# A recurrence's first tiles and states loaded in the stage before it, two clears moved to another engine, and the last stores of that stage awaited later

## The edit

`early_delta` makes the recurrence's buffers for four tiles, the parameter rows, the sample states and the last 640 columns of the attention's result ahead of both stages, with the semaphores that go with them. SyncE issues the rows, tiles 0 to 2 and the sample states in the attention, after its second piece is stored. The clear of the sample states moves to GpSimd in the attention, after the masks and before the four weight copies; the clears of the other two buffers move to GpSimd in the recurrence, between the squares of tile 1 and the first masks of tile 0. The attention's end waits for its first three stores; the last prompt piece and the sample's are awaited at the end of the recurrence.

```diff
+DELTA_SLOTS, MIX_LAST = 4, 512
+def early_delta(nc, ctx, masks):
+    shapes = {"convT": [P, DELTA_SLOTS, CONV_CHUNKS, P], "zba": [P, DELTA_SLOTS, ZBA_W], "s_state": [P, DEC_B, B_HEADS // 2, P],
+              "a_log": [P, B_HEADS], "dt_bias": [P, B_HEADS], "norm_w": [P, HD],
+              "mix_last": [P, A_GROUP, MIX_LAST + DEC_B * DEC_T]}
+    E = {n: masks.enter_context(nc.sbuf_tensor(f"d_{n}", s, F32)) for n, s in shapes.items()}
...
+def load_delta_tile(sp, E, n, tokens, S):
+    b = n % DELTA_SLOTS
+    sp.dma_start(E["convT"][:, b], S["convT"][:, :, tokens].rearrange("f p t -> p f t")).then_inc(E["tile_loaded"][b], 16)
+    sp.dma_start(E["zba"][:, b], S["zba"][tokens, :]).then_inc(E["tile_loaded"][b], 16)
...
 # stage_window, SyncE
-            for i in range(1, PIECES):
-                store(i)
+            store(1)
+            for row in ("a_log", "dt_bias", "norm_w"):
+                sp.dma_start(E[row][:], row_broadcast(IN[f"b_{row}"])).then_inc(E["rows_loaded"], 16)
+            load_delta_tile(sp, E, 0, new, S)
+            for n in (1, 2):
+                load_delta_tile(sp, E, n, slice((n - 1) * P, n * P), S)
+            sp.wait_ge(s["s_state_blank"], 1)
+            for hh in range(2):
...
+                sp.dma_start(E["s_state"][r].rearrange("p b j v -> p (b j) v")[:, :, r], src).then_inc(E["s_state_loaded"], 16)
+            store(2)
+            sp.wait_ge(s["moved"], 16 * (5 + DEC_B))
+            store(3)
+            sp.wait_ge(s["mix_stored"], 16 * (PIECES - 1))
             sp.wait_ge(s["s_mix_copied"], 1)
-            sp.dma_start(S["mixT"][0:G, :, new].rearrange("g p t -> p g t"), mix[:, :, new]).then_inc(s["mix_stored"], 16)
-            sp.wait_ge(s["moved"], 16 * (5 + DEC_B))
-            sp.wait_ge(s["mix_stored"], 16 * (PIECES + 1))
+            sp.dma_start(S["mixT"][0:G, :, new].rearrange("g p t -> p g t"), mix_last[:, :, PIECE:]).then_inc(E["mix_stored"], 16)
 # stage_window, GpSimd
             build_delta_masks(pool, M)
+            pool.memset(E["s_state"][:], 0.0).then_inc(s["s_state_blank"], 1)
             for n in range(4):
                 copy_first_part(pool, n, w_sums, IN, S)
...
 # stage_delta, SyncE
-            load(0)
-            sp.wait_ge(loaded[0], 32)
-            load(1)
-            sp.wait_ge(loaded[1], 32)
-            load(2)
-            sp.wait_ge(s["blank_ready"], 1)
-            for hh in range(2):
...
-                sp.dma_start(s_state[r].rearrange("p b j v -> p (b j) v")[:, :, r], src).then_inc(s["s_state_loaded"], 16)
             load(3)
...
             sp.wait_ge(s["mix_stored"], 16 * TILES)
+            sp.wait_ge(E["mix_stored"], 32)
 # stage_delta, GpSimd
-            for row, src in ((a_log, "b_a_log"), (dt_bias, "b_dt_bias"), (norm_w, "b_norm_w")):
-                pool.dma_start(row[:], row_broadcast(IN[src])).then_inc(s["rows_loaded"], 16)
...
             square(1)
+            for t in (s_wT, s_qT):
+                last = pool.memset(t[:], 0.0)
+            last.then_inc(s["blank_ready"], 1)
             first_masks(0)
 # stage_delta, ScalarE, wT_copied
                 if sample(n):
+                    act.wait_ge(s["blank_ready"], 1)
 # stage_delta, VectorE
             scale_kv(0)
-            for t in (s_state, s_wT, s_qT):
-                last = dve.memset(t[:], 0.0)
-            last.then_inc(s["blank_ready"], 1)
             matrices(0, 0)
```

More of the change, by code:

```diff
@@ L1804, in add_second_part, with stage_window @@
     pool.dma_start(total[rows], second[rows], accum_op=ALU.add, max_dma_last_dim=4 * D_FF // 2).then_inc(w_sums["added"], 16)
-def stage_window(nc, K, M, w_sums, IN, OUT, S):
+DELTA_SLOTS, MIX_LAST = 4, 512
[4 more added lines that the diff above has]
+    E = {n: masks.enter_context(nc.sbuf_tensor(f"d_{n}", s, F32)) for n, s in shapes.items()}
+    E["tile_loaded"] = [signal(nc, ctx, "early_delta", f"tile_loaded{b}") for b in range(DELTA_SLOTS)]
+    for n in ("rows_loaded", "s_state_loaded", "mix_stored"):
+        E[n] = signal(nc, ctx, "early_delta", n)
+    return E
+def load_delta_tile(sp, E, n, tokens, S):
+    b = n % DELTA_SLOTS
+    sp.dma_start(E["convT"][:, b], S["convT"][:, :, tokens].rearrange("f p t -> p f t")).then_inc(E["tile_loaded"][b], 16)
+    sp.dma_start(E["zba"][:, b], S["zba"][tokens, :]).then_inc(E["tile_loaded"][b], 16)
+def stage_window(nc, K, M, E, w_sums, IN, OUT, S):
     TILES, PIECE = SEQ // P, 512
@@ L1825, in stage_window @@
         restT = sb("probs_restT", [P, 2, G, P])
-        mix = sb("mixA", [P, G, TOKENS])
+        mix, mix_last = sb("mixA", [P, G, SEQ - MIX_LAST]), E["mix_last"]
         sink = sb("sink_rows", [P, A_HEADS])
@@ L1845, in stage_window @@
                              "s_bias_ready s_exps_done s_p_ready s_turned s_copied_dve s_copied_act s_out_done s_mix_copied "
-                             "rows_ps rows_ready moved mix_stored")
+                             "rows_ps rows_ready moved mix_stored s_state_blank")
         loaded = [signal(nc, ctx, "window", f"qkv_loaded{i}") for i in range(PIECES)]
@@ L1884, in store @@
                 sp.wait_ge(s["mix_copied"], (i + 1) * PER)
-                sp.dma_start(S["mixT"][0:G, :, at].rearrange("g p t -> p g t"), mix[:, :, at]).then_inc(s["mix_stored"], 16)
+                src, done = (mix[:, :, at], s["mix_stored"]) if i < PIECES - 1 else (mix_last[:, :, 0:PIECE], E["mix_stored"])
+                sp.dma_start(S["mixT"][0:G, :, at].rearrange("g p t -> p g t"), src).then_inc(done, 16)
             store(0)
@@ L1890, in _ @@
                 sp.dma_start(rows(OUT["s_a_k"])[b, keep:, :], ak_rows[b * DEC_T:(b + 1) * DEC_T, 1]).then_inc(s["moved"], 16)
-            for i in range(1, PIECES):
-                store(i)
+            store(1)
[6 more added lines that the diff above has]
+            for hh in range(2):
+                r = slice(hh * C, (hh + 1) * C)
+                src = IN["state_b_ssm"][0].rearrange("b (j a) k v -> a k (b j) v", a=2)[hh]
+                sp.dma_start(E["s_state"][r].rearrange("p b j v -> p (b j) v")[:, :, r], src).then_inc(E["s_state_loaded"], 16)
[3 more added lines that the diff above has]
+            sp.wait_ge(s["mix_stored"], 16 * (PIECES - 1))
             sp.wait_ge(s["s_mix_copied"], 1)
-            sp.dma_start(S["mixT"][0:G, :, new].rearrange("g p t -> p g t"), mix[:, :, new]).then_inc(s["mix_stored"], 16)
-            sp.wait_ge(s["moved"], 16 * (5 + DEC_B))
-            sp.wait_ge(s["mix_stored"], 16 * (PIECES + 1))
+            sp.dma_start(S["mixT"][0:G, :, new].rearrange("g p t -> p g t"), mix_last[:, :, PIECE:]).then_inc(E["mix_stored"], 16)
         @block.gpsimd
@@ L2064, in copy_out @@
                 act.wait_ge(s["out_done"], t + 1)
-                act.activation(mix[:, :, t * P:(t + 1) * P], ps_O[:, 0:G * P].rearrange("d (g q) -> d g q", g=G), ACT.Identity
+                at = t * P - (SEQ - MIX_LAST)
+                act.activation(mix_last[:, :, at:at + P] if at >= 0 else mix[:, :, t * P:(t + 1) * P], ps_O[:, 0:G * P].rearrange("d (g q) -> d g q", g=G), ACT.Identity
                                ).then_inc(s["mix_copied"], 1)
@@ L2179, in _ @@
             dve.wait_ge(s["s_out_done"], 2)
-            dve.tensor_copy(mix[:, :, new].rearrange("d g (b t) -> d g b t", b=DEC_B),
+            dve.tensor_copy(mix_last[:, :, PIECE:].rearrange("d g (b t) -> d g b t", b=DEC_B),
                             ps_O[:].rearrange("d (b x) -> d b x", b=DEC_B)[:, :, 0:G * DEC_T].rearrange(
@@ L2771, in build_delta_masks, with stage_delta @@
     pool.drain()
-def stage_delta(nc, K, M, first_group, w_sums, IN, OUT, S):
+def stage_delta(nc, K, M, E, first_group, w_sums, IN, OUT, S):
     TILES = SEQ // P + 1
@@ L2793, in stage_delta @@
         sb_r = lambda name, shape: ctx.enter_context(nc.sbuf_tensor(name, shape, F32R))
-        chT = sb("d_convT", [P, SLOTS, CONV_CHUNKS, P])
-        zba = sb("d_zba", [P, SLOTS, ZBA_W])
+        chT, zba, s_state = E["convT"], E["zba"], E["s_state"]
         squares = sb("d_squares", [P, H, P])
@@ L2821, in stage_delta @@
         mix = sb("d_mix", [P, J, P])
-        s_state, s_faded = sb("d_s_state", [P, DEC_B, J, P]), sb("d_s_faded", [P, DEC_B, J, P])
+        s_faded = sb("d_s_faded", [P, DEC_B, J, P])
         s_wT, s_qT = sb("d_s_wT", [P, DEC_B, J, P]), sb("d_s_qT", [P, DEC_B, J, P])
@@ L2828, in stage_delta @@
         eps = sb("d_eps", [P, 1])
-        a_log, dt_bias, norm_w = sb("d_a_log", [P, H]), sb("d_dt_bias", [P, H]), sb("d_norm_w", [P, HD])
+        a_log, dt_bias, norm_w = E["a_log"], E["dt_bias"], E["norm_w"]
         ps_P, ps_U, ps_V, ps_Y = (ps(f"ps_d_{n}", [P, 512]) for n in ("prepared", "update", "v", "LX"))
@@ L2833, in stage_delta @@
         SS, GC, SEQ_SUM = 0, 2 * H, 4 * H
-        s = signals(nc, ctx, "delta", "rows_loaded blank_ready a_log_exp halves_ready masks_ready "
+        s = signals(nc, ctx, "delta", "blank_ready a_log_exp halves_ready masks_ready "
```

(35 more changed lines are left out.)

## The computation

```python
oa = swa_prompt(aq, ak, av, a_sinks)          # A: banded attention (samples: swa_cached)
bconv, new_bconv = causal_dwconv(bqkv, b_conv_c, b_conv_w)
bq, bk, bv = jnp.split(jax.nn.silu(bconv), 3, axis=-1)      # then q and k normed to length 1
beta = jax.nn.sigmoid(bb)
gdec = -jnp.exp(b_a_log) * jax.nn.softplus(ba + b_dt_bias)
ob, new_ssm = gated_delta(bq, bk, bv, gdec, beta, b_ssm_c, CHUNK if prompt else t)
ob = ob * lax.rsqrt(jnp.mean(ob * ob, -1, keepdims=True) + RMS_EPS) * b_norm_w
ob = (ob * jax.nn.silu(bz)).reshape(b, t, B_W)
...                                            # C: stick-breaking attention
mix = jnp.concatenate([oa, ob, oc], axis=-1) @ w_out

# in gated_delta, for each chunk of each head
v_new = u_i - w_i @ s
o = (q_i * jnp.exp(gc_i)) @ s + a_i @ v_new
s = s * jnp.exp(g_last) + (k_i * jnp.exp(g_last - gc_i)).T @ v_new
```

## Where the time went without the edit

| what | value |
| --- | --- |
| median of three runs (lowest to highest) | 3431.31 us (3429.79 to 3431.88) |
| the profiled execution: time, span | 3431.84 us, 3430.2 us |
| busy over the span: TensorE, VectorE, ScalarE, GpSimd | 93%, 65%, 44%, 18% |
| last tiles and samples of the attention, 735 to 826 us: TensorE busy, granted clock, DMA share | 84.79 of 91 us, 0.99, 0.83 |
| across the barrier, 826 to 842 us | 6.50 of 16 us, 0.71, 0.69 |
| recurrence, 842 to 858 us | 6.62 of 16 us, 0.50, 0.52 |
| recurrence, 858 to 880 us | 10.87 of 22 us, 0.50, 0.40 |
| recurrence, 880 to 900 us | 14.33 of 20 us, 0.84, 0.40 |
| recurrence, 900 to 930 us | 27.56 of 30 us, 0.85, 0.36 |

### Profiler output for the unedited kernel

The page is one execution under the profiler, slowest core; times in us unless marked ns, Lnnn a source line. Parts: engine busy times, 40 slices in busy tenths (PEclk is TensorE's granted clock), DMA queues, the critical chain, the costliest instruction groups (busy, mean ns, idle before and its releaser), DMA issues. The chain is left out here.

```text
span 3430.2 us, 65776 instructions
## 1 busy us (share of the span) xinstructions
PE 3187.6 (93%) x26023; PEld 2830.6 (83%) x26023; DVE 2216.2 (65%) x3349; ACT 1510.0 (44%) x2844; POOL 624.6 (18%) x811
## 2 busy tenths in 40 slices
PE   5999999967799998999899699999999999999996
PEld 3999999955688886666688699999999998888885
DVE  4556556755355544666677777787787775576677
ACT  2434444444244444666433344454454444444454
POOL 1000000030366654100011222122212221000000
PEclk8999999988799999999999899999999999999999
DMA  7577766768335343533466354444444445676675
GB/s 273 169 226 229 206 186 196 203 191 289 63 88 122 88 99 83 175 129 125 145 180 203 107 178 137 137 147 147 127 136 137 138 146 213 200 244 193 227 253 195
DMA packets 639810, 576.99 MB, mean 168 GB/s; under 512 B 69227, under 2 KB 552794, under 8 KB 639218
## 3 DMA queue, kind: packets, MB, share of 16 engines
q1 hardware_dynamic: 598460, 458.77, 43.8%
q0 software_dynamic: 19840, 94.23, 9.6%
q10 hardware_dynamic: 21216, 19.93, 1.8%
HBM read 472.22 MB, written 147.79 MB: 181 GB/s over the span
## 5 line engine op out<-in xcount | busy, mean ns | idle before, releaser
L1338 PE MATMUL ps_products<-up_x_high,up_w_high 128*128 128x364 f32 (+1 forms) x1848 | 612.1, 331 | 25.5 <-DVE early_mixT L1465 12.8
L1342 PE MATMUL ps_products<-up_x_high,up_w_low 128*128 128x364 f32 (+1 forms) x1848 | 609.2, 330 | 0.0
L1340 PE MATMUL ps_products<-up_x_low,up_w_high 128*128 128x364 f32 (+1 forms) x1848 | 609.2, 330 | 0.0
L1338 PEld LDWEIGHTS ps_products<-up_x_high,up_w_high 128*128 128x128 f32 x1848 | 350.5, 190 | 31.7 <-issue 23.3
L1340 PEld LDWEIGHTS ps_products<-up_x_low,up_w_high 128*128 128x128 f32 x1848 | 350.9, 190 | 0.0
L1342 PEld LDWEIGHTS ps_products<-up_x_high,up_w_low 128*128 128x128 f32 x1848 | 350.0, 189 | 0.0
L1671 PE MATMUL ps_down<-w_down_high,hidden_high 128*128 128x512 f32 x748 | 293.0, 392 | 8.6 <-DVE hidden_low L1707 8.5
L1671 PE MATMUL ps_down<-w_down_high,hidden_low 128*128 128x512 f32 x748 | 291.4, 390 | 0.0
L1671 PE MATMUL ps_down<-w_down_low,hidden_high 128*128 128x512 f32 x748 | 291.4, 390 | 0.0
L452 PE MATMUL ps_feature<-hT_high,w_in_high 128*128 128x384 f32 (+1 forms) x816 | 271.8, 333 | 9.5 <-DVE hT_low L626 8.4
L1685 ACT ACTIVATE w_down_high<-early_w_chunk 128x512 fp32r<-128x512 f32 x220 | 139.2, 633 | 289.8 <-PE ps_down L1671 242.7
(11 more groups left out here) (466 smaller groups left out, 6927.9 us busy)
## 6 DMA issues: line engine op xcount, KB each, us to landing
early_w_chunk<-in_w_down SPq DMA_DIRECT2D x220, 256.0 KB, 2.9
w_in_ring<-in_w_in SPq DMA_DIRECT2D x84, 512.0 KB, 4.3
early_w_chunk<-scratch_hidden SPq DMA_DIRECT2D x132, 256.0 KB, 3.5
w_ada_ring<-in_w_ada SPq DMA_DIRECT2D x48, 512.0 KB, 5.8
first_group<-scratch_w_row_sums SPq DMA_DIRECT2D x66, 256.0 KB, 3.1
first_group<-in_w_gate SPq DMA_DIRECT2D x66, 256.0 KB, 4.1
first_group<-scratch_w_col_sums SPq DMA_DIRECT2D x33, 512.0 KB, 6.6
up_w_raw<-scratch_w_row_sums SPq DMA_DIRECT2D x66, 256.0 KB, 3.4
```

What stands on the lines that cost most here:

```text
L1338: pe.matmul(out, w_high[:, i, cols], x_high[:, i, k, 0:n], start=(k == 0 and i not in (M6, M7)), stop=False, skip_group_check=True)
L1340: pe.matmul(out, w_high[:, i, cols], x_low[:, i, k, 0:n], start=False, stop=False, skip_group_check=True)
L1342: last = pe.matmul(out, w_low[:, i, cols], x_high[:, i, k, 0:n], start=False, stop=(k == HALF_K - 1), skip_group_check=True)
```

## Forecast, written ahead of the run

The prediction took TensorE to fill the stages on both sides and to wait for three things between them. Gains of 5.0, 4.7 and 4.5 us sum to 14.2 us, giving 3417 us, range 3411 to 3424.

## Timing with the edit

Change in run time: +0.15%.

The changed kernel takes 3436.29 us (median of 17 runs, 3431.67 to 3438.07); the kernel before, run beside it, 3429.86 us (17 runs, 3424.93 to 3435.12). The ratio on record is 1.0015, with a 95% interval of 1.0008 to 1.0021 (it is not the quotient of the two medians, which is 1.0019): 3 to 7 us slower, where 14 us less were forecast. Measured once more beside the kernel before, at a later time, the same changed kernel came out at 3431.15 us against 3432.53 us, ratio 0.9997 (0.9987 to 1.0007). So the two intervals together leave anything from 0.1% faster to 0.2% slower, and neither holds the forecast 0.4% faster.

The account below looks back on a forecast made before the run.

Parts of the forecast that it names:

- The early loads add 3 MB to nearly full DMA queues: Loads moved into the attention: they delay the weight copies, which nobody reads before 890 us, so the 14.2 us gain survives.
- The three stores still awaited are old enough by then: At the attention's end: its first three stores, still awaited, would not hold the recurrence's start near 835.2 us.
- The attention's end: Barrier before the recurrence: with the sample's store no longer awaited, the recurrence begins near 835.2, not 840.13 us; 5.0 us gained.
- The opening: Recurrence's start: with rows and tile present, GpSimd's tile 0 work starts 1.2 us in, not 5.9; 4.7 us gained.
- the clears: Tile 0 in the recurrence: VectorE takes the first half's products without waiting behind clears, now on GpSimd; 4.5 us gained.
- What follows starts as much earlier: After the recurrence's opening: TensorE is busy 367.32 of 387 us from 960 to 1347 us, so the 14.2 us gain survives.
- The rival, a clock kept at half: TensorE's stretch to 930 us: another rhythm of gaps keeps half clock, 28 us more, giving 3445 us; slower had chance 0.03.

## Afterwards

### Why the prediction was wrong

The cause of the measured outcome: the loads that the change puts into the attention stop SyncE, the engine that issues them, and the attention's own stores stand behind them in its program. With the four weight copies of 5632 KB running, issuing three tiles' loads held SyncE from 787.0 to 844.8 us; the store of the third piece came at 847.9, the last at 854.75 instead of 833.13, and the recurrence began 20.0 us after the start of the attention's last copy instead of 7.6 (this gap is the stage's end). That loss, 12.4 us in one pair of traces and 9.8 in another, pays back all that the shorter opening and the moved clears give, 9.9 and 9.8 us. Two runs show it. With the loads put back behind the barrier the gap was 6.4 us and the kernel took 3422.65 us, ratio to the kernel before 0.9994 (0.9985 to 1.0004). With the loads left early but the weight copies issued after the barrier, the same issues took 0.4 to 3.6 us each and the gap was 2.6 us; that kernel took 3467.85 us for another reason, a drain of 57.44 us on GpSimd.

- "The early loads add 3 MB to nearly full DMA queues, which delays the weight copies, but nobody reads those before 890 us": this step failed. It counted bytes and asked only who reads the copies. The delay fell on the small side: the first tile's channels landed in 53.8 us, not 4.3, and the engine that issues could not go on.
- "The three stores still awaited are old enough by then": false, since the third was issued only at 847.9. Even with one tile loaded early, 3423.28 us, it came at 817.2, landed at 842.5 and held the barrier: a gap of 8.1 us.
- The attention's end, forecast as 5.0 us gained and measured as 12.4 lost: wrong also without the early loads. The prediction took the sample's store, landing at 838.4, for the only thing that ended late. But GpSimd's fourth weight copy lands at 837.7 in the same trace, and a barrier waits for it too: with the stores awaited late and no early load, the stage began at 838.16, 1.7 us after that copy's landing at 836.5, though SyncE had been free since 832.8. In each of the eleven traces the next stage begins 1.6 to 1.7 us after whichever comes last: an awaited store's landing, the fourth copy's, or SyncE's last issue. So no more than 0.7 us was to be had in this trace of the kernel before, 1.3 and 1.8 in two others. With the copies out of the attention the gap shrank to 2.6 us.
- The opening, 4.7 us, and the clears, 4.5 us: right. From the stage's start to the first inverse of tile 0 it took 22.2 us instead of 32.1; with the clears moved but the loads behind the barrier it took 26.9, so 5.2 us are the clears' and 4.7 the opening's. The change moves three clears, one of them into the attention. GpSimd's clear of 3072 columns took 2.66 us, not up to 3.5, so the two ended at 876.9, just as the second half's matrices were formed.
- "What follows starts as much earlier": so it is within what the traces can tell. The stretch from the first inverse to the next stage took 488.4 and 487.6 us in one pair, 487.1 and 481.7 in the other.
- The rival, a clock kept at half: not seen as a cause. The changed kernel's granted clock was 0.67 from 880 to 900 us and 0.77 to 930, where before had 0.84 and 0.85, but it had entered this part 6.7 us later, and the stretch behind the first inverse was no longer than before.

Why so few bytes take so long is shown in part, by the packets that the changed kernel's two queues moved: q0 has the weight copies, q1 what SyncE issues (packets, MB, share of 16 engines). From 804 to 816 us, then from 824 to 836 us:

```profile
q0 software_dynamic: 84, 3.66, 94.5%
q1 hardware_dynamic: 84, 0.02, 0.7%
```

```profile
q0 software_dynamic: 655, 3.68, 88.9%
q1 hardware_dynamic: 658, 0.34, 10.2%
```

Each queue moved as many packets as the other, whether the copies' packets had 44 KB on average, as in the first stretch, or 5.6 KB. So beside these copies a load takes time by its number of rows and by the size of the packets that it meets, hardly by its bytes. The norm weights' rows, 128 of 256 B, fell into the stretch of 44 KB packets and landed 36.7 us after their issue, at 822.9. The first tile's channels, 1152 rows of 512 B, stood behind them and landed at 840.8. The first long issue, 32.33 us, ended at 820.1, about when these channels began to move (28 packets of q1 from 816 to 820 us, 160 from 820 to 824). So a good part of it was spent on the small rows of the parameters ahead, not on the tile. The Trainium skill, page "DMA: Bandwidth & Descriptors", section "Queues, rings and completion order", says that each DMA engine "round-robins between the queue rows it has work for, at *packet* granularity"; the trace agrees, with 84 packets beside 84 and 658 beside 655. Not shown is how much the queue takes before an issue is held, and no run changed a packet's size or left the parameter rows behind the barrier.

What stays open: the exact sum of the whole. Over 17 runs the changed kernel was 0.15% slower, in the later measurement not slower at all (0.9997, 0.9987 to 1.0007). The loss at the stage's end differs by 2.6 us between the two pairs of traces, and the recurrence after its first inverse by 5.9 between the two traces of the changed kernel. The clears alone gained 5.5 us up to the first inverse by the trace, but the kernel with them alone measured 1.0004 (0.9994 to 1.0014); moving only the buffers measured 0.9986 (0.9977 to 0.9996), for which its trace shows no reason. Taking only the late await away from the kernel with the loads put back cost 1.4 us in the gap and 3.8 in the median. These two kernels, the one with a single tile early and the one with the copies moved were timed together, and the kernel before was timed beside them but not traced, so its rounds there are not known. Effects of 4 or 5 us in 3430 are at the edge of what these medians settle.

### What to carry to other kernels

Before a load is moved earlier, look at what else fills the DMA queues at its new place and in how large packets, count the load's own packets and not its bytes, and ask what stands behind it in the program of the engine that issues it. Short rows beside a bulk copy can stop that engine for tens of us, so the stores on the path go first, or the loads go where the queues are quiet. And before an awaited transfer is taken off a barrier, find everything that ends near it: a transfer that lands 0.7 us earlier is the next to hold it.

### What the runs showed of the hardware that was not expected

- A DMA issue on SyncE, 0.4 to 0.6 us when the queues are free, lasts up to 34.5 us behind loads of short rows while bulk copies run; the profile shows it as the length of the issue and not as a wait.
- Beside a bulk copy on another queue, a queue of short rows moves one packet for each of the copy's: 84 beside 84 while the copy's packets had 44 KB, 658 beside 655 while they had 5.6 KB. 32 KB in 128 rows took 36.7 us to land, 4.0 us in the kernel before, where GpSimd issued them after the copies.
- A drain on GpSimd also waits for the transfers that GpSimd itself started: with four copies under way it lasted 57.44 us and ended 0.3 us after the last had landed (ratio of that kernel 1.0124). The end of a stage does the same: with the last stores not awaited, the next stage began 1.7 us after GpSimd's last copy had landed, though SyncE was free 5.4 us before.
- The recurrence's steady rounds come in two lengths, 26.3 and 27.1 us, with a few between: of twelve in a row 8, 7 and 8 were of the long kind in three traces of before, 7 and 1 in the two traces of after, 3 with only the buffers moved, and 3 in each of four traces taken together: loads put back, the same with all stores awaited, one tile early, copies moved. In the changed kernel alone TensorE's wait for VectorE's copy of the inverse is 13.7 us in sum with 7 long rounds and 8.2 us with 1. One program can thus differ by 5 us from trace to trace without any change in it.
